# Items of at most 32 tokens in four 32-column tiles: a second body for the expert loop

### Which function is being tuned?

```python
def _moe(xt, w_router, b_router, w_gate_up, b_gate_up, w_down, b_down):   # xt: 320 tokens x 1024, float32
    logits = xt @ w_router + b_router                # 32 experts
    top_logit, top_expert = lax.top_k(logits, 4)
    gates = jax.nn.softmax(top_logit, axis=-1)
    ...
    def expert_block(args):                          # the tokens of one expert
        xb, e = args
        gu = xb @ w_gate_up[e] + b_gate_up[e]        # 1024 -> 2 x 1024
        gate = jnp.minimum(gu[:, :1024], 7.0)
        up = jnp.clip(gu[:, 1024:], -7.0, 7.0)
        h = (up + 1.0) * gate * jax.nn.sigmoid(1.702 * gate)
        return h @ w_down[e] + b_down[e]             # 1024 -> 1024
    ...
    # sum over each token's 4 experts, weighted by gates
```

### What does the change do?

The routing step now writes one more table, a flag for each item that says whether it holds at most 32 tokens. For a flagged item, TensorE takes a second body: its stationary operand is 32 columns wide, and up moves to 32 partitions beside gate's 32, so that the four outputs of gate and up lie in four tiles of 32 columns. In down, odd row blocks go to a tile of their own beside the even ones, and the two partial sums are added by the selection matrix of `combine`, whose second 32 rows repeat the first. VectorE picks that row pattern by the flag, and in a branch clamps up with two 32-partition operations that move it back beside gate. The order of work and the transfers stay as they are.

```diff
 EXTRA_AT = NE // 2
-TAB_ST, TAB_E, TAB_W = 1, 64, 128
+TAB_ST, TAB_E, TAB_S, TAB_W = 1, 64, 128, 192
 MAX_ITER = (NE + OVER) // 2
...
 C_W = 834 + 64
+HALF = SLOTS // 2
...
         one_row = cst[:, C_ONE0:C_ONE0 + 64]
+        iotas = own("iotas", [128, 2 * SLOTS])
         cw = own("cw", [128, 32 * CC])
...
         st6 = own("st6", [128, 6])
+        counts = own("counts", [128, 1])
         mv = own("mv", [128, NC, 2])
...
                 e = pe.value_load(tab[0:1, bass.ds(2 * i + (t + TAB_E), 1)], min_val=0, max_val=NE - 1)
-                return e, pe.value_load(odd_tab[0:1, bass.ds(e, 1)], min_val=0, max_val=1)
-
-            def gate_up(i, t, e, odd):
+                few = pe.value_load(tab[0:1, bass.ds(2 * i + (t + TAB_S), 1)], min_val=0, max_val=1)
+                return e, few, pe.value_load(odd_tab[0:1, bass.ds(e, 1)], min_val=0, max_val=1)
+
+            def gate_up(i, t, e, few, odd):
                 n = 2 * i + t
...
                     pe.wait_ge(S("y_add"), 6 * i + 5)
-                xs = [xg[:, k, 64 * t:64 * t + 64] for k in range(KD)]
-                for q in range(4):
-                    row = 32 * (q // 2)
-                    last = mm(PS[q // 2][64 * (q % 2):64 * (q % 2) + 64, :], ones[row:row + 1, 0:SLOTS],
-                              bias[row:row + 1, 512 * (q % 2):512 * (q % 2) + 512], True, False)
-                last.then_inc(S("bias_used"), 1)
-
-                def rows(k, part):
-                    if k % 2 == 0 and part == 0:
-                        pe.wait_ge(S(f"gu_in{k // 2}"), 8 * e + 16)
-                    elif k % 2 == 0 and part == 3:
-                        pe.wait_ge(S(f"gu_odd{k // 2}"), 8 * e + 8)
-                    elif k % 2 == 0:
-                        pe.wait_ge(S(f"gu_in{k // 2}"), 16 * e + 16)
+
+                def body(small):
+                    m = HALF if small else SLOTS
+                    outs_ = []
                     for q in range(4):
-                        at = parts[part] + 2048 * (k % 4) + 512 * q
-                        last = mm(PS[q // 2][64 * (q % 2):64 * (q % 2) + 64, :], xs[k], sb[:, at:at + 512], False, k == KD - 1)
-                    if k == KD - 1:
-                        last.then_inc(S("gu_done"), 1)
-                    elif k % 2 == 1:
-                        last.then_inc(S(f"gu_used{k // 2}"), 1)
-                with pe.If(odd < 1):
-                    for k in range(4):
-                        rows(k, 0)
-                with pe.If(odd > 0):
-                    for k in range(4):
-                        rows(k, 3)
-                for k in range(4, KD):
-                    rows(k, 1)
+                        p = 64 * (q % 2) + (HALF * (q // 2) if small else 0)
+                        outs_.append(PS[q // 2][p:p + m, :])
+                    for q in range(4):
+                        row = 32 * (q // 2)
+                        last = mm(outs_[q], ones[row:row + 1, 0:m],
+                                  bias[row:row + 1, 512 * (q % 2):512 * (q % 2) + 512], True, False)
+                    last.then_inc(S("bias_used"), 1)
+
+                    def rows(k, part):
+                        if k % 2 == 0 and part == 0:
+                            pe.wait_ge(S(f"gu_in{k // 2}"), 8 * e + 16)
+                        elif k % 2 == 0 and part == 3:
+                            pe.wait_ge(S(f"gu_odd{k // 2}"), 8 * e + 8)
+                        elif k % 2 == 0:
+                            pe.wait_ge(S(f"gu_in{k // 2}"), 16 * e + 16)
+                        for q in range(4):
+                            at = parts[part] + 2048 * (k % 4) + 512 * q
+                            last = mm(outs_[q], xg[:, k, 64 * t:64 * t + m], sb[:, at:at + 512], False, k == KD - 1)
+                        if k == KD - 1:
+                            last.then_inc(S("gu_done"), 1)
+                        elif k % 2 == 1:
+                            last.then_inc(S(f"gu_used{k // 2}"), 1)
+                    with pe.If(odd < 1):
+                        for k in range(4):
+                            rows(k, 0)
+                    with pe.If(odd > 0):
+                        for k in range(4):
+                            rows(k, 3)
+                    for k in range(4, KD):
+                        rows(k, 1)
+                with pe.If(few < 1):
+                    body(False)
+                with pe.If(few > 0):
+                    body(True)
...
-            def down(i, t, e):
+            def down(i, t, e, few):
                 n = 2 * i + t
                 pe.wait_ge(S("h"), n + 1)
                 for c in range(4):
                     last = tr(PS[4][:, 128 * c:128 * c + 128], hsb[:, 128 * c:128 * c + 128])
                 last.then_inc(S("h_tr"), 1)
-                for k in range(KD):
-                    if k in (0, 2):
-                        pe.wait_ge(S("h_ev"), 2 * n + 1 + k // 2)
-                    if k % 4 == 0:
-                        pe.wait_ge(S(f"dn_in{k // 4}"), 16 * e + 16)
-                    lhsT = hT[:, 128 * (k % 4) + 64 * (k // 4):128 * (k % 4) + 64 * (k // 4) + 64]
-                    for hf in range(2):
-
-                        p = 64 * (t ^ hf)
-                        last = mm(PS[2 + hf][p:p + 64, :], lhsT, dn_w[:, k, 512 * hf:512 * hf + 512], k == 0, k == KD - 1)
-                    if k == 3:
-                        last.then_inc(S("dn_used0"), 1)
-                last.then_inc(S("dn_done"), 1)
+
+                def rows(small):
+                    for k in range(KD):
+                        if k in (0, 2):
+                            pe.wait_ge(S("h_ev"), 2 * n + 1 + k // 2)
+                        if k % 4 == 0:
+                            pe.wait_ge(S(f"dn_in{k // 4}"), 16 * e + 16)
+                        at = 128 * (k % 4) + 64 * (k // 4)
+                        for hf in range(2):
+
+                            p = 64 * (t ^ hf)
+                            if small:
+                                p += HALF * (k % 2)
+                                last = mm(PS[2 + hf][p:p + HALF, :], hT[:, at:at + HALF], dn_w[:, k, 512 * hf:512 * hf + 512],
+                                          k < 2, k >= KD - 2)
+                            else:
+                                last = mm(PS[2 + hf][p:p + 64, :], hT[:, at:at + 64], dn_w[:, k, 512 * hf:512 * hf + 512],
+                                          k == 0, k == KD - 1)
+                        if k == 3:
+                            last.then_inc(S("dn_used0"), 1)
+                    last.then_inc(S("dn_done"), 1)
+                with pe.If(few < 1):
+                    rows(False)
+                with pe.If(few > 0):
+                    rows(True)
...
             with pe.Fori(0, n_iter) as i:
-                e0, odd0 = item(i, 0)
-                gate_up(i, 0, e0, odd0)
+                e0, few0, odd0 = item(i, 0)
+                gate_up(i, 0, e0, few0, odd0)
                 combine(i)
-                down(i, 0, e0)
-                e1, odd1 = item(i, 1)
-                gate_up(i, 1, e1, odd1)
+                down(i, 0, e0, few0)
+                e1, few1, odd1 = item(i, 1)
+                gate_up(i, 1, e1, few1, odd1)
...
                 pe.wait_ge(S("selT"), i + 2)
-                down(i, 1, e1)
+                down(i, 1, e1, few1)
             pe.wait_ge(S("xg"), n_iter + 1)
...
             dve.tensor_copy(gc[:], PS[7][:, 128:159]).then_inc(S("gains"), 1)
+            dve.tensor_copy(iotas[:, 0:SLOTS], iota)
+            for at in (SLOTS, SLOTS + HALF):
+                dve.tensor_copy(iotas[:, at:at + HALF], iota[:, 0:HALF])
             dve.wait_ge(S("root"), 1)
...
             ts(extra[:], cnt, float(SLOTS), None, ALU.is_gt)
+            dve.tensor_copy(counts[0:NE, :], cnt[:, 0:1])
             for b in range(2, T // SLOTS):
...
             dve.drain()
-            tt(tmpP[:], before[:], P[:], ALU.mult).then_inc(S("routed"), 1)
+            tt(tmpP[:], before[:], P[:], ALU.mult)
+            dve.drain()
+            ts(before[:], before[:], counts[0:NE, 0:1], BIG + HALF, ALU.add, ALU.is_le)
+            dve.drain()
+            tt(before[:], before[:], P[:], ALU.mult).then_inc(S("routed"), 1)
             dve.wait_ge(S("route_mm"), 8)
+            dve.tensor_copy(tab_f[0:1, TAB_S:TAB_S + 64], PS[6][0:1, 448:512])
             ts(tab_f[0:1, TAB_E:TAB_E + 64], PS[6][0:1, 384:448], -1.0, None, ALU.add)
...
+            def is_few(i, t):
+                return dve.value_load(tab[0:1, bass.ds(2 * i + (t + TAB_S), 1)], min_val=0, max_val=1)
+
             def select(i):
...
+                rows = [iotas[:, bass.ds(SLOTS * is_few(i, t), SLOTS)] for t in range(2)]
                 for c in range(NC):
                     pos = [posI[:, c, bass.ds(2 * i + t, 1)] for t in range(2)]
                     gat = [gateI[:, c, bass.ds(2 * i + t, 1)] for t in range(2)]
                     for k in range(3):
```

(12 more changed lines are left out.)

### What did one profiled run look like?

One profiled execution on the slowest core, in us unless ns is written; L12 is line 12 of the kernel. 1 busy time (PEld: TensorE's weight loads), 2 busy tenths in 40 slices (PEclk: granted clock), 3 DMA queues, 4 the chain that ended last, 5 costly groups with the idle time before them and its releaser, 6 DMA issues.

```text
span 1557.4 us, 20115 instructions
## 1 busy us (share of the span) xinstructions
PE 1451.7 (93%) x6981; PEld 683.9 (44%) x6982; DVE 485.7 (31%) x1078; ACT 241.0 (15%) x545; POOL 63.7 (4%) x74
## 2 busy tenths in 40 slices
PE   5996899997897999999999999999999999999997
PEld 3654556564544344344344334434344344434433
DVE  2146665664325131131131221221121221221212
ACT  1122333332410011011011101110011101110110
POOL 2013110101210000000000000000000000000000
PEclk9998999999898999999999999999999999999999
DMA  8014111210431799999889999999997899998642
GB/s 294 24 40 144 31 31 38 53 31 14 169 159 55 300 420 418 419 420 420 342 333 403 420 421 419 418 421 420 416 422 312 333 421 416 421 421 326 274 157 92
DMA packets 98200, 431.75 MB, mean 277 GB/s; under 512 B 19098, under 2 KB 27605, under 8 KB 65396
## 3 DMA queue, kind: packets, MB, share of 16 engines
q1 hardware_dynamic: 96862, 429.61, 68.9%
q0 software_dynamic: 688, 1.20, 0.3%
q10 hardware_dynamic: 622, 0.59, 0.1%
HBM read 429.51 MB, written 2.23 MB: 277 GB/s over the span
## 4 chain that ended last, share of the span: by engine, by line
PE 81%; DMA 6%; DVE 4%; SPq 3%; ACT 2%; issue 2%; DVEq 2%; ACTq 1%
PE bank L510 77%; DMA arena<-in_b_gate_up_dram 5%; PE bank L513 4%; SPq L327 2%; ACT arena L1046 1%; DVE arena L1284 1%; DMA arena<-in_w_in_dram 1%; SPq L331 1%; DMA arena<-in_conv_w_dram 1%; SPq L354 1%; DVE m L1284 1%; DVE m L1488 0%; DVEq L1553 0%; DVEq L1422 0%; DVE arena L1287 0%
## 5 line engine op out<-in xcount | busy, mean ns | idle before, releaser
L510 PE MATMUL bank<-arena 128*64 128x512 f32 (+8 forms) x5768 | 1306.6, 514 | 30.6 <-ACT arena L1046 20.8
L510 PEld LDWEIGHTS bank<-arena 128*64 128x64 f32 (+2 forms) x5768 | 576.2, 158 | 723.3 <-issue 649.2
L1287 DVE TENSOR_SCALAR arena<-bank 128x512 f32<-128x512 f32 (+1 forms) x74 | 47.0, 676 | 764.3 <-PE bank L510 764.3
L1046 ACT ACTIVATE arena<-bank 128x256 f32<-128x256 f32 (+3 forms) x264 | 121.6, 487 | 486.6 <-PE bank L510 259.1
L513 PE MATMUL bank<-cst,arena 128*128 128x128 f32 (+5 forms) x663 | 103.8, 288 | 39.8 <-DMA arena<-in_conv_w_dram 12.9
L513 PEld LDWEIGHTS bank<-cst,arena 128*128 128x128 f32 (+5 forms) x663 | 78.9, 147 | 78.0 <-issue 46.5
L1252 ACT ACTIVATE arena<-arena 128x512 f32<-128x512 f32 x36 | 22.7, 630 | 558.9 <-DVE arena L1287 558.9
L1284 DVE TENSOR_TENSOR arena<-arena,bank 128x512 f32<-128x512 f32 (+1 forms) x135 | 83.7, 676 | 23.6 <-PE bank L510 23.4
L1525 DVE TENSOR_REDUCE s<-arena 128x8 f32<-128x512 f32 x64 | 43.9, 686 | 78.7 <-ACT arena L1177 76.5
L510 PE MATMUL bank<-arena,cst 1*64 1x512 f32 (+4 forms) x308 | 45.0, 608 | 12.0 <-DMA arena<-in_b_gate_up_dram 7.0
L1518 DVE SCALAR_TENSOR_TENSOR arena<-arena,cw 128x256 f32<-128x256 f32 x128 | 55.8, 476 | 0.1
(11 more groups left out here) (169 smaller groups left out, 275.9 us busy)
## 6 DMA issues: line engine op xcount, KB each, us to landing
arena<-in_w_gate_up_dram SPq DMA_DIRECT2D x128, 2048.0 KB, 17.8
arena<-in_w_down_dram SPq DMA_DIRECT2D x64, 2048.0 KB, 14.0
arena<-in_cache_kv_latent_dram SPq DMA_DIRECT2D x64, 128.0 KB, 2.0
arena<-in_w_in_dram SPq DMA_DIRECT2D x2, 2048.0 KB, 18.0
arena<-in_w_out_dram SPq DMA_DIRECT2D x1, 4096.0 KB, 12.8
arena<-in_w_in_dram SPq DMA_DIRECT2D x2, 1344.0 KB, 9.8
arena<-in_w_uq_dram SPq DMA_DIRECT2D x1, 1152.0 KB, 9.1
arena<-in_x_prompt_dram SPq DMA_DIRECT2D x1, 1024.0 KB, 7.3
```

Of the source, the lines that this page charges most:

```text
L510: return pe.matmul(out, lhsT, rhs, start=a, stop=b)
L1046: return act.activation(out, in_, ACT.Copy)
L1287: return dve.tensor_scalar(out, a, s1, s2, op0, op1) if s2 is not None else dve.tensor_scalar(out, a, s1, None, op0)
```

### How long did it take before?

| what | value |
|---|---|
| median of 3 runs | 1561.35 us (1561.08 to 1561.6) |
| the profiled execution: its time, its span | 1559.27 us, 1557.4 us |
| TensorE matmul busy | 1451.7 us, 93% of the span |
| VectorE, ScalarE busy | 485.7 us (31%), 241.0 us (15%) |
| weights of the experts | 192 transfers of 2048 KB (128 gate/up, 64 down) |
| items, counted by the sigmoid of each | 36 |
| bytes moved in 40 slices of 38.9 us, GB/s, slices 14 to 40 | 300 420 418 419 420 420 342 333 403 420 421 419 418 421 420 416 422 312 333 421 416 421 421 326 274 157 92 |
| granted TensorE clock, mean of the span | 0.982 of full speed |

### What was expected?

The prediction took the weight stream at 420 GB/s to become the bound: last landing 1446 us plus about 20 us is 1466 in the trace, 1470 timed; with a few us lost at extra items, 1476 us, range 1460 to 1510.

### Did it help?

New time over old: 0.972, so faster.

The changed kernel takes 1517.9 us (median of 4 runs, 1516.75 to 1518.49) against 1561.47 us for the kernel before on the same chip: a ratio of 0.972, 95% interval 0.9703 to 0.9737, so 43.6 us less. The prediction was 1476 us, with a range of 1460 to 1510.

The account below looks back on a forecast made before the run.

Parts of the forecast that it names:

- Four 32-column tiles overlap: In TensorE's small items, four 32-column tiles run together at about 120 ns an instruction, against 222 ns on 64 columns.
- The work saved: In TensorE's expert loop, 10.5 us less for each of 12 to 16 small items, 125 to 165 us together.
- A good part of it would go to waiting for weights: At the kernel's end, not all of the 125 to 165 us saved on TensorE arrives, as weights need 929 us.
- The end of the stream: Weight transfers for 31 experts, 390 MB from about 517 us at 420 GB/s, land no earlier than 1446 us.
- a few us stay lost at extra items: At the four extra items (36 against 32 experts), a few us of the gain stay lost.
- the sum of 1470 us: Whole kernel: last weights at 1446 us plus about 20 us give 1466 in the trace, 1470 in timed runs.
- The stretch at 254 GB/s: In the weight transfers, idle DMA time such as this stretch returns as TensorE frees buffers sooner.
- The time behind the last piece: After the last weight piece, the last down rows, copy, combine and output take about 20 us.
- The longer VectorE step costs nothing at the end: In small items, VectorE's second operation and branch add about 1 us behind the combine matmuls, nothing at the end.
- The other side: In TensorE's small items, tiles don't overlap beyond two, nothing is saved, 0.5 us an item is added: 1575 us; slower 0.05.

### Why was the prediction right about the limit and 42 us too low?

The main cause of the measured outcome is this: the weights of the experts stream at 420 GB/s through nearly the whole loop, and TensorE's saved time counts only in two places, where TensorE holds that stream up, at the four experts that have two items, and after the last weight has landed. A small item, of at most 32 tokens, is called narrow where it takes the 32-column body and wide where it takes the 64-column one. With four small items narrow, the second ones of those experts, and the other 14 wide, the kernel took 1525.2 us, which is 37.2 us of gain. With the 14 narrow and those four wide it took 1550.7 us, a gain of 11.7 us, of which about 10 us is the very last item. The full change gained 43.6 us, 5.3 us less than the two together; why narrow first items cost that is open in part.

- **Four 32-column tiles overlap: right.** About 120 ns an instruction was expected, a price taken from a 128x128 matmul, another form. It occupied 124 ns in the changed kernel, and 113 ns at full clock against 225 ns on 64 columns when the weight transfers were halved. The Trainium skill, "TensorEngine Tiling (Array Packing)", section Performance Considerations, lists two-fold column tiling for a free dimension of 64 of the stationary operand and four-fold for 32; the 225 to 113 ns agree with that step from two tiles to four.
- **The work saved: right in the sum, by two misses that cancel.** I expected 10.5 us for a small item and 12 to 16 of them, 125 to 165 us together. With halved transfers (one run of each kernel) the change was worth 165.8 us, but there are 18 small items, more than my range, at 9.2 us each, less than my price. Eight of the 104 instructions of an item, those of the bias, did not get faster.
- **A good part of it would go to waiting for weights: right.** TensorE's waits for transfers in the loop rose from 7.0 to 91.2 us.
- **The end of the stream: the step that failed.** I took the last weight piece (one transfer of 2 MB) to land at 1446 us, 390 MB at 420 GB/s without a pause, and wrote that "a few us stay lost at extra items"; the forecast has 6 us for them. The last piece landed at 1494.9 us. A standstill is the time by which the distance between two landings exceeds the usual 5.04 us, and at the four experts with two items the stream stood still for 42.3 us: 6.9, 8.5, 4.8 and 22.1 us. With the second items left out entirely it had no standstill behind the start of the loop, the last piece landed at 1451.9 us and the kernel took 1471.0 us. So the sum of 1470 us held for an unbroken stream (there 5.9 us of a later last landing and 4.1 us less behind it nearly cancel), and the term for the experts with two items was sized at a few us where it measured 42.
- **Why a standstill, even behind a TensorE that was waiting.** While the first item of such an expert runs, only the first two of the next expert's six pieces have a free buffer; the others wait for the second item. A wide first item takes 28.3 us from its start, the stream needs 10 us for the two pieces, and the rest of its own expert's pieces land in the first 17 us or so. At expert 8 the first item began at 738.9 us, the two pieces had landed by 766.0, and the next load could be issued only at 770.4 us, after the second item began at 767.2. This wait for the second item's start did not get shorter (5.8 us of standstill before, 6.9 after). What went are 9.2 us behind it, in which the wide second item had given its buffers free more slowly than the stream fills them. At experts 29 and 30 two such pairs follow one another with one expert left: its first two pieces had already come by 1432.5 us, and between 1436 and 1471.5 us there was nothing that could be loaded. The stretch at 254 GB/s that I had read as idle time to be won back was mostly this place, and only two fifths of it came back: 36.4 us of standstill became 22.1 us.
- **The time behind the last piece: right.** About 20 us was expected, 21.0 us measured. Before it was 32.3 us.
- **The longer VectorE step costs nothing at the end: right.** TensorE waited 1.8 us in the whole loop for VectorE.
- **The other side, tiles that don't overlap and 1575 us, did not occur.** Its sum was also low: 0.5 us for each of 36 items on 1561 us is 1579 us.

The lower clock is no cause. In the stretch from 540 to 764 us TensorE's granted clock averages 0.90 of 2.4 GHz in the changed kernel, a mix of its two levels 1.2 and 2.4 GHz. With only the four second items narrow it is 1.00, and both move 419 GB/s. In the changed kernel the clock's four falls to the lower level in that stretch came in pauses of 7.4 to 8.0 us in which TensorE waited for transfers. TensorE's busy time fell by 138.7 us, and by 180.5 us (1452.9 to 1272.4) with the transfers halved, where the loop ran at 1.00: the difference is for the most part matmuls that ran longer at the lower level, in time that would have been waited anyway. The Trainium skill, "TensorE: Matmul & The Clock Gate", Part 1, has the clock follow the engine's activity; that the clock fell just where TensorE paused agrees.

The wait that the profile puts first, 86.1 us for the gate/up bias rows (8 KB an expert, loaded behind two weight pieces), is mostly the same wait for the stream under another name: with the bias loads left out 74.5 us of waits stood at the weights instead. Not all of it, though: that kernel was 16.8 us faster, 1501.1 us. In its trace 6.7 us of that are pieces that land closer together (5.00 us instead of 5.04) and 9.0 us are less standstill. Why the small loads space out the large ones was not tried.

### What carries over to other kernels?

When an engine's work and the transfers behind it are close to each other (here 28.7 us of TensorE an item, 30.0 us of weights an expert), the worth of faster work is what it takes off the transfers' standstills, plus the work behind the last transfer. List the standstills one by one (the time of each distance between landings beyond the usual one) before summing. Where several passes share one set of buffers, a standstill ends only when the last pass begins to release them, so here it shrank with the passes of those experts and not with the work saved elsewhere; here two such places in a row near the end were the worst, 26.9 of 42.3 us. Four of the 18 small items, narrow alone, gave 37.2 us where all 18 gave 43.6.

### What did the runs show that I had not expected?

- 31 pairs of bias rows, 8 KB an expert among 12.6 MB of weights, lengthen the mean distance between the landings of 2 MB pieces from 5.00 to 5.04 us, 6.7 us in the loop. Nearly all of it lies in the one distance of each expert in which its bias rows are loaded: 5.20 us on average, 4.98 us without them, while the other distances agree within 0.03 us. Together with their place behind two weight pieces the rows cost 16.8 us.
- Eight bias instructions on 32 columns take 1.06 us and on 64 columns 1.09 us (with the weight transfers halved), while the weight instructions go from 225 to 113 ns. The four tiles did not speed up the bias.
- When the stream has run empty a 2 MB piece lands 7.5 us after its issue (770.4 to 777.9 us), where a piece in a full stream comes 5.0 us behind the last, so the standstill there is some 2.5 us longer than the wait for the buffer.
